# Two query halves at a time in the samples' block, halved key masks, and value products per head in layer 1's memory attention

### Which function is being tuned?

```python
# gated_delta_rule, one chunk (for the samples: the 4 tokens of one sequence)
e = u_i - jnp.einsum('bhck,bhkv->bhcv', w_i, S)
o = jnp.einsum('bhck,bhkv->bhcv', q_i, S) + jnp.einsum('bhij,bhjv->bhiv', qk_i, e)
S = S * d_i[..., None, None] + jnp.einsum('bhck,bhcv->bhkv', k_i, e)

def memory_attention(q, mk, mv):
    s = jnp.einsum('blhd,bmhd->bhlm', q, mk, preferred_element_type=F32) * MEM_HD ** -0.5
    p = jax.nn.softmax(s, axis=-1).astype(mv.dtype)
    return jnp.einsum('bhlm,bmhd->blhd', p, mv)
```

### What does the change do?

In the samples' block the scores, the output products, the maxima and the final copy of the memory attention are made for two units at once, with the products of the two 64-row or 64-column halves alternating; each unit gets its own buffer for turned probabilities. The keys of the samples (`KdS`) and the errors (`e`) are held twice, on rows 0 to 31 and 32 to 63; the key masks (`km`) then hold four sequences on each row half, and `second` alternates between the halves. The order of the steps on TensorE, ScalarE and VectorE is written out by hand. GpSimd makes head 1's masks and the last two gate scalings in the samples' block and no longer in the block before. In layer 1 the order of the score products is 0, 2, 1, 3, and each head's value product writes only its 64 columns of the output instead of all 128.

```diff
-        def unit_scores(pe, u):
+        def pair_scores(pe, c):
+            wait_after(pe, m_x, 2 * c)
             for a in range(2):
-                ins = TE.matmul(pp[j][:, 512 + a * MEM:512 + (a + 1) * MEM], qmT[k, a, c * P:(c + 1) * P], mem_kT[k, 0, a, :], start=True, stop=True)
+                for j in range(2):
+                    k = slice(64 * j, 64 * j + 64)
+                    ins = TE.matmul(pp[j][:, 512 + a * MEM:512 + (a + 1) * MEM], qmT[k, a, c * P:(c + 1) * P], mem_kT[k, 0, a, :], start=True, stop=True)
...
+        def pair_out(pe, c):
+            pe.wait_ge(m_e, 2 * c + 2)
+            wait_after(pe, m_k, c)
             for a in range(2):
                 for m in range(2):
-                    at = a * P + 64 * j
-                    ins = TE.matmul(pp[3][64 * j:64 * j + 64, 512 + a * P:512 + (a + 1) * P], mem_v[:, 0, m, at:at + 64], m_prT[:, 2 * a + m, :],
-                                    start=(m == 0), stop=(m == 1))
+                    for j in range(2):
+                        at = a * P + 64 * j
+                        pT = m_prT[j].rearrange("p (k t) -> p k t", t=P)
+                        ins = TE.matmul(pp[3][64 * j:64 * j + 64, 512 + a * P:512 + (a + 1) * P], mem_v[:, 0, m, at:at + 64], pT[:, 2 * a + m, :],
+                                        start=(m == 0), stop=(m == 1))
...
-            G.tensor_tensor(km[k], bc(KdS[:, h, :], 1, DB), bc(const("col_of")[0:NS, :], 2, P), ALU.mult).then_inc(s_km, 1)
+            G.tensor_tensor(km[k], bc(KdS[:, h, :], 1, DB // 2), bc(const("col_of_halves")[0:2 * NS, :], 2, P), ALU.mult).then_inc(s_km, 1)
...
-                    if c == NC_P - 1:
-                        pool.wait_ge(s_g, 3)
-                        pool.wait_ge(s_w, 1)
-                        sample_masks(0)
-                        sample_masks(1)
-                    else:
+                    if c < NC_P - 1:
                         scale_gate(c)
-                scale_gate(NC_P - 1)
-                scale_gate(NC_P)
+                pool.wait_ge(s_g, 4)
+                pool.wait_ge(s_w, 1)
+                sample_masks(0)
...
-                    for b in range(DB):
-                        ins = TE.matmul(pp[b // 4][:, (b % 4) * P:(b % 4 + 1) * P], km[h % 2][:, b, :], e[:, h, :], start=True, stop=True)
+                    for b in range(DB // 2):
+                        for n in range(2):
+                            k = slice(NS * n, NS * n + NS)
+                            ins = TE.matmul(pp[n][:, b * P:(b + 1) * P], km[h % 2][k, b, :], e[k, h, :], start=True, stop=True)
...
             @block.gpsimd
             def _(pool):
+                sample_masks(1)
                 for h in range(2, DN_H):
                     sample_masks(h)
+                    if h < 4:
+                        scale_gate(NC_P - 3 + h)
...
+                    for n in range(2):
+                        ins = S.activation(e[NS * n:NS * n + NS, h, :], pp[2][o:o + NS, 0:P], ACT.Copy)
...
-                            for h in range(MH):
+                            for h in (0, 2, 1, 3):
                                 j, a = divmod(h, 2)
...
-                            for h in range(MH):
+                            for a in range(2):
                                 for m in range(2):
-                                    ins = TE.matmul(pp[3][:, h * P:(h + 1) * P], mem_v[:, l, m, (h % 2) * P:(h % 2 + 1) * P],
-                                                    prT[:, 2 * h + m, :], start=(m == 0), stop=(m == 1))
+                                    for j in range(2):
+                                        at = a * P + 64 * j
+                                        ins = TE.matmul(pp[3][64 * j:64 * j + 64, a * P:(a + 1) * P], mem_v[:, l, m, at:at + 64],
+                                                        prT[:, 2 * (2 * j + a) + m, :], start=(m == 0), stop=(m == 1))
...
+                        if c < NC_P:
+                            V.tensor_copy(mergedT[:, 6:8, c * P:(c + 1) * P], pp[3][:, 0:2 * P].rearrange("p (a t) -> p a t", a=2)).then_inc(s_k, 1)
+                            return
```

More of the change, by code:

```diff
@@ L64, in shape_constants @@
     parts["col_of"] = (np.arange(P)[:, None] // DS == np.arange(DB)[None, :])
+    parts["col_of_halves"] = (np.arange(P)[:, None] % NS // DS == np.arange(DB // 2)[None, :] + DB // 2 * (np.arange(P)[:, None] // NS))
     pos = np.concatenate([np.arange(SEQ), np.tile(PAST + np.arange(DS), DB)]).astype(np.float32)
@@ L87, in shape_constants @@
     parts["causal"] = np.where(j <= i, 0.0, -BIG)
-    delta = ["lower_big", "upper_neg"] + [f"level{s}" for s in LEVELS] + ["level1T", "upper_s", "lower_s", "same_s", "row_of", "col_of"]
+    delta = ["lower_big", "upper_neg"] + [f"level{s}" for s in LEVELS] + ["level1T", "upper_s", "lower_s", "same_s", "row_of", "col_of", "col_of_halves"]
     parts = {n: parts[n] for n in [n for n in parts if n not in delta] + delta}
@@ L1012, in build @@
         UNITS = 2 * NC_P
-        m_pr, m_prT = [qkT[:, k, 0:SEQ] for k in range(2)], qkT[:, 2, 0:SEQ].rearrange("p (k t) -> p k t", t=P)
+        m_pr, m_prT = [[qkT[:, k + n, 0:SEQ] for n in range(2)] for k in (0, 2)]
         m_stat = sb("unit_stat", [P, 4, UNITS, 2], where=DL)
@@ L1033, in unit_turn, with pair_max @@
             ins.then_inc(m_t, 1)
[L1035 to L1038, removed]
+        def pair_out(pe, c):
+            pe.wait_ge(m_e, 2 * c + 2)
+            wait_after(pe, m_k, c)
             for a in range(2):
                 for m in range(2):
-                    at = a * P + 64 * j
-                    ins = TE.matmul(pp[3][64 * j:64 * j + 64, 512 + a * P:512 + (a + 1) * P], mem_v[:, 0, m, at:at + 64], m_prT[:, 2 * a + m, :],
-                                    start=(m == 0), stop=(m == 1))
-            ins.then_inc(m_o, 1)
[L1046 to L1049, removed]
+                    for j in range(2):
[3 more added lines that the diff above has]
+                                        start=(m == 0), stop=(m == 1))
+            ins.then_inc(m_o, 1)
+        def pair_max(dve, d, c):
+            dve.wait_ge(m_s, c + 1)
+            for u in (2 * c, 2 * c + 1):
+                d(V.tensor_reduce(m_stat[:, 0, u, :], pp[u % 2][:, 512:1024].rearrange("p (h m) -> p h m", h=2), AX, ALU.max))
+                V.tensor_scalar(m_stat[:, 1, u, :], m_stat[:, 0, u, :], -m_scale, None, ALU.mult).then_inc(m_m, 1)
         def unit_norm(dve, d, u):
@@ L1055, in unit_norm, with pair_keep @@
             V.tensor_tensor(v, v, bc(m_stat[:, 3, u, :], 2, MEM), ALU.mult).then_inc(m_p, 1)
[L1057 to L1061, removed]
+        def pair_keep(dve, c):
+            dve.wait_ge(m_o, c + 1)
+            V.tensor_copy(uT[:, 6:8, c * P:(c + 1) * P], pp[3][:, 512:512 + 2 * P].rearrange("p (a t) -> p a t", a=2)).then_inc(m_k, 1)
         def unit_exp(act, u):
@@ L1073, in unit_turned @@
             act.wait_ge(m_t, u + 1)
-            wait_after(act, m_o, u)
-            S.activation(m_prT, pp[2][:, 512:1024].rearrange("p (k t) -> p k t", t=P), ACT.Copy).then_inc(m_e, 1)
+            wait_after(act, m_o, u // 2)
+            S.activation(m_prT[u % 2], pp[2][:, 512:1024], ACT.Copy).then_inc(m_e, 1)
         rows_o = tok[0]
@@ L1094, in build @@
         KbS, VbS = (t[0:NS] for t in head_tiles(x_flat, 3072, 3840))
-        KdS = head_tiles(ring[0], 4096)[0][0:NS]
-        e = KbS
+        KdS = head_tiles(ring[0], 4096)[0][0:2 * NS]
+        e = head_tiles(x_flat, 3072)[0][0:2 * NS]
         wts = sb("w_samples", [P, DN_H, NS], where=DL)
@@ L1182, in build, with scale_gate @@
         qwm = v_rows[:, 2048:3072].rearrange("p (k b n) -> p k b n", k=2, b=DB)
-        km = [toks[0:NS, 1, 2 * k:2 * k + 2, :].rearrange("t c n -> t (c n)")[:, 0:DB * P].rearrange("t (b n) -> t b n", b=DB)
-              for k in range(2)]
+        km = [toks[0:2 * NS, 1, k, 0:DB // 2 * P].rearrange("t (b n) -> t b n", b=DB // 2) for k in range(2)]
+        def scale_gate(c):
+            zv = zs[:ROWS[c], c, :].rearrange("p (h d) -> p h d", d=P)
+            G.tensor_tensor(zv, zv, bc(g_on[:ROWS[c], :], 1, DN_H), ALU.mult)
         def load_state(sp, h):
@@ L1316, in _ @@
             def _(pool):
-                def scale_gate(c):
-                    zv = zs[:ROWS[c], c, :].rearrange("p (h d) -> p h d", d=P)
-                    G.tensor_tensor(zv, zv, bc(g_on[:ROWS[c], :], 1, DN_H), ALU.mult)
+                kept_samples = 0
                 for c in range(NC_P):
@@ L1328, in _ @@
                     if c >= 1:
-                        for dst, src, f in (((KbS, 1, beG), (VbS, 2, beta)), (), ((KdS, 1, ekd),))[c - 1]:
+                        for dst, src, f in (((KbS, 1, beG), (VbS, 2, beta)), (), ((KdS[0:NS], 1, ekd), (KdS[NS:2 * NS], 1, ekd)))[c - 1]:
+                            if c == NC_P - 1:
+                                for g in range(2):
+                                    pool.wait_ge(d_D[g], NC_P)
+                                pool.wait_ge(s_g, kept_samples)
```

(127 more changed lines are left out.)

### Where does the old version spend its time?

One profiled execution on the slowest core, in us unless ns is written; L12 is line 12 of the kernel. 1 busy time (PEld: TensorE's weight loads), 2 busy tenths in 40 slices (PEclk: granted clock), 3 DMA queues, 4 the chain that ended last, 5 costly groups with the idle time before them and its releaser, 6 DMA issues. The chain is left out here.

```text
span 1608.0 us, 22031 instructions
## 1 busy us (share of the span) xinstructions
PE 1378.0 (86%) x8615; PEld 909.2 (57%) x8615; DVE 591.6 (37%) x1412; ACT 354.4 (22%) x943; POOL 222.2 (14%) x223
## 2 busy tenths in 40 slices
PE   6999999898879689978759999999878869998880
PEld 3688876686644555544426675666554355554440
DVE  3355537544621422311126444554341141231115
ACT  2144234242230111110112022234231101111102
POOL 0000000144200022222221001001000012222213
PEclk9999999798969879999988999999889969999996
DMA  9893021413345579999964104016155079999985
GB/s 314 250 211 121 34 85 21 112 41 128 111 166 211 215 267 381 381 391 402 398 235 158 38 1 197 1 66 228 39 205 235 2 302 337 381 396 402 403 320 189
DMA packets 119601, 336.77 MB, mean 209 GB/s; under 512 B 28885, under 2 KB 69437, under 8 KB 94623
## 3 DMA queue, kind: packets, MB, share of 16 engines
q1 hardware_dynamic: 103218, 283.29, 48.7%
q0 software_dynamic: 15040, 47.74, 8.3%
q10 hardware_dynamic: 1248, 4.46, 0.7%
HBM read 305.00 MB, written 46.17 MB: 218 GB/s over the span
## 5 line engine op out<-in xcount | busy, mean ns | idle before, releaser
L2132 PE MATMUL pp<-ring,uT 128*64 128x256 f32 x1728 | 224.9, 402 | 40.0 <-issue 32.6
L2132 PEld LDWEIGHTS pp<-ring,uT 128*64 128x64 f32 x1728 | 122.2, 138 | 134.1 <-issue 66.5
L555 PE MATMUL pp<-uT,ring 128*128 128x272 f32 x576 | 135.2, 393 | 0.9 <-PEq L359 0.9
L555 PEld LDWEIGHTS pp<-uT,ring 128*128 128x128 f32 x576 | 108.2, 190 | 22.0 <-issue 1.0
L1813 PE MATMUL pp<-ring,uT 128*128 128x512 f32 x256 | 114.9, 613 | 4.3 <-PEq L135 4.3
L2171 DVE COPY uT<-pp 128x128 f32<-128x128 f32 x64 | 18.7, 292 | 237.6 <-PE pp L2142 237.6
L2153 PE MATMUL pp<-ring,uT 128*64 128x512 f32 x432 | 101.8, 592 | 1.2 <-ACT uT L2183 1.2
L2177 ACT ACTIVATE uT<-pp 128x128 f32<-128x128 f32 x64 | 17.7, 277 | 368.4 <-PE pp L2132 368.4
L2307 POOL DMA_INDIRECT expert_rows<-uT,row_of_slot x64 | 64.7, 1011 | 239.1 <-ACT uT L2183 239.1
L1813 PEld LDWEIGHTS pp<-ring,uT 128*128 128x128 f32 x256 | 50.2, 197 | 67.8 <-issue 67.8
L2302 POOL DMA_INDIRECT consts<-normed_rows,token_of_slot x64 | 61.0, 954 | 177.6 <-PE pp L2120 145.7
(11 more groups left out here) (613 smaller groups left out, 2210.2 us busy)
## 6 DMA issues: line engine op xcount, KB each, us to landing
ring<-in_w_exp_gate SPq DMA_DIRECT2D x54, 1024.0 KB, 21.7
ring<-in_w_exp_up SPq DMA_DIRECT2D x54, 1024.0 KB, 28.2
ring<-in_w_exp_down SPq DMA_DIRECT2D x54, 1024.0 KB, 28.5
expert_rows<-consts SPq DMA_DIRECT2D x1, 12544.0 KB, 64.1
ring<-in_w_in_a SPq DMA_DIRECT2D x4, 3072.0 KB, 14.9
scaled_rows<-in_w_exp_gate SPq DMA_DIRECT2D x10, 1024.0 KB
scaled_rows<-in_w_exp_up SPq DMA_DIRECT2D x10, 1024.0 KB
scaled_rows<-in_w_exp_down SPq DMA_DIRECT2D x10, 512.0 KB, 23.9
```

Of the source, the lines that this page charges most:

```text
L555: TE.matmul(pp[n % 2][:, at], w[:, j, ct * P:(ct + 1) * P], uT[:, j, t], start=(j == 0), stop=(j == DJ - 1))
L2132: ins = TE.matmul(pp[0][q * SLOTS:(q + 1) * SLOTS, b * 512:b * 512 + 2 * P], xT[b][:, j, :], w[:, :, j, q, :], start=(j == 0), stop=(j == ...
```

### How long did it take before?

| what | us |
|---|---|
| median of three executions | 1611.39 |
| the profiled execution, its own time | 1609.77 |
| its span in the profile | 1608.0 |
| TensorE busy over the span | 1378.0 |
| VectorE, ScalarE, GpSimd busy over the span | 591.6, 354.4, 222.2 |
| samples' block, first matmul to the first instruction of the next block | 381.51 to 438.41 |
| one head's turn in it (first output product of a unit to that of the next, 404.36 to 411.69) | 7.33 |
| layer 1's memory attention, first matmul to that of the next block | 1177.79 to 1221.44 |

### Did it help?

Run time went down by 1.1%.

The kernel after takes 1593.55 us (median of four executions, 1587.69 to 1594.27). Against the kernel before the ratio is 0.9894, with a 95% interval from 0.9849 to 0.9939: about 17 us less of 1611. (The median of before's four executions is 1626.69 us, because two of them took 1642 us; the ratio leaves those two out.) The span of the profiled execution fell from 1608.0 to 1591.3 us.

The account below looks back on a forecast made before the run. The prediction took TensorE to set the samples' block's pace, with VectorE taking over after the change. Gains of 5 (barrier), 12 (samples' block) and 2.5 us (layer 1) sum to 19.5 us, giving 1592 us, range 1583 to 1603.

Parts of the forecast that it names:

- the second: Samples' block: less TensorE work by pairing and alternating halves, plus the fuller start, counted as 12 us; block 45 us, not 57.
- TensorE's saved 13 us: Samples' block: pairing outputs and scores saves some 7 us, the state updates 6 us over six heads.
- VectorE as the new limit: Samples' block: VectorE, over 5 us of work a head plus waits, takes the pace from TensorE; 12 us counted in all.
- The barrier: End of the block before: moving GpSimd's masks (3.3 us) and two gate scalings (3.55 us) away gains 5 us.
- the last state's store: End of the samples' block: it still waits some 5 us for this store to land.
- Layer 1: Its memory attention: value products fall from 2.05 to about 1.1 us, two of four chunks on the path; 2.5 us gained.
- What follows the block only shifts: After the samples' block: what follows starts at a barrier and should only shift in time.
- The way to the other side: Samples' block: 32-row halves do not overlap, waits grow; about 1612 us, no gain, slower if late gate scalings hold up masks.

### Why was the prediction right in its range and wrong in its block?

**The time and its sum.** I forecast 1592 us (1583 to 1603) and a gain of 5 us at the barrier, 12 in the samples' block and 2.5 in layer 1, 19.5 us in all; the kernel takes 1593.55 us and the traces show 16.7 us. The range held. The term that was mis-sized is the second, the samples' block: forecast 12 us, measured 7.33.

**The main cause of the gain** is TensorE's shorter work in the samples' block, which lost 7.33 of its 56.90 us, and the end of the block before, where 5.01 us of waiting for GpSimd went away; 2.48 us of the first trace are layer 1's. TensorE was the limit of the samples' block (51.87 us busy of 56.90). Paired score products cost 1.13 us for two units as they had for one, paired output products 1.09 us as for one, and the state update went from 2.05 to 1.16 us a head. With the state updates' row halves one behind the other in place of alternating, that group took 1.71 us: 0.55 of its 0.89 us come from alternating, and what gave the rest was not tried. For the scores alternating is not what makes the halves overlap: the prediction took its 1.14 us for four score products from layer 1, whose old order has two products of one half and then two of the other, and in the new, alternating order they took 1.13. The Trainium skill's page "TensorEngine Tiling (Array Packing)", in "Key Properties", says that different tiles of the array can load weights and multiply in parallel; the trace agrees.

**The step that failed** is the one in which TensorE's saved 13 us became 12 of the block. I said that VectorE would take over the pace, and gave a part of the gain away for that. I did not ask what TensorE's new waits would do to TensorE. In the written-out order it comes to the turning of unit 4 (the transposes of its probabilities) while VectorE still decays a state: it waits 1.84 us, and right behind that wait the granted clock falls from 1.00 to 0.50 for about 9 us. With that wait filled by products that nobody reads, and everything else as it was, the clock stayed at 1.00, the block took 43.33 us in place of 48.06, and the kernel 1588.35 us in place of 1593. With a ready state update moved ahead of the waiting step, a swap of two lines, the block took 42.77 us and the kernel 1588.67 us. So the change without the fall would have cut the block by 13.6 us (56.90 - 43.33): the saved work was sized well, even low, and 4.7 us of it was given back by the clock. A further 1.5 us between two traces of the same kernel (49.57 and 48.06 us) was the clock at the block's start, low in one and not in the other. Not all of the 13.6 us is saved work either: in the kernel before the block began at 0.50. With only GpSimd's work moved into it, that block began at 1.00 and reached its first transposes 0.8 us earlier (5.60 us after its start in place of 6.38).

**VectorE as the new limit** was half true. In the kernel after it is busy 34.28 of 49.57 us, more than any engine but TensorE. In the kernel with the swapped steps it is busy 35.42 of 42.77 us and TensorE 36.40, so neither alone is the limit; the order in which each waits for the other is.

**The barrier** was right at 5 us for the stage, and the move of GpSimd's work alone gives it: with that part alone put into the kernel before, the stage ahead of the block shrank from 10.84 to 5.83 us. The time did not follow there (ratio 1.0017, from 0.9971 to 1.0063): in its trace TensorE waited 2.09 us for VectorE a few microseconds later, the clock stood at 0.50 for some 10 us behind that, and 1.9 of the 5 us were left after the first turn. By this one trace the step that failed above failed here too: a saving became a wait, and behind the wait the clock fell. I missed that the halved key masks would have given 1.7 us of it anyway. Taken back from the kernel after, the move was worth about 3.5 us (1596.58 against 1593.09, four executions each), and 2.5 us by the two stages of the traces. And the block's end did not wait 5 us for the last state's store, as I had it: the store, issued 5.13 us before the end in the kernel before, was issued 3.97 us before it in the kernel after, and the end came 0.28 us behind VectorE's last copy of the attention's outputs.

**Layer 1**, forecast at 2.5 us, is 2.48 in the first trace, but that is in part luck. In three of six traces with this code (of the kernel after and of variants that leave layer 1 alone) the block took 41.2 us, and in three 43.4 to 43.5 against 43.65 before: with the value products at 1.09 us in place of 2.05, TensorE waits 1.97 us for VectorE ahead of the third chunk's transposes in place of 1.03, and in those three the clock falls to 0.50 behind that wait. Taken together with the stage ahead of it, which was shorter by about as much in just those three, the gain is 1.3 to 2.1 us. The new order of its score products gave nothing (1.14 and 1.13 us).

**What follows the block only shifts** was right within what traces differ by: 739.4 us to layer 1's memory attention before, 739.8 after, and 737.8 to 740.1 over six traces. The way to the other side did not come: no part of the gain was lost to masks that arrive late.

### What carries over to other kernels?

Before shortening the work of an engine that never stops, list the places where it will then wait, and what is ready to run there: the stretch of low clock behind one wait of 1.84 us cost this kernel 4.7 us, and swapping two steps got it back. Put work that no one needs soon behind the last step that others wait for at a barrier; where it goes, look at the engines beside it: here VectorE's work took 34.95 us of the block with the moved work of GpSimd in it and 32.87 without it. And compare stages between traces by landmarks and at the same granted clock, or the price of an edit hides in how long the clock was low.

### What did the runs show of the hardware that was not expected?

A single wait of 1.84 us, after 20 to 25 us of nearly unbroken work at a clock of 1.00, was followed by a fall to 0.50 in all four traces of kernels that leave it unfilled (the kernel after twice, the one with the row halves in order, and the one with GpSimd's move undone). The fall lasted from about 402.7 to 412 us in one and from 405 to 408 in another, where it began some 3 us behind the wait. Where it was filled, or became two waits of 0.43 and 0.80 us, the clock stayed at 1.00 until the block's last waits, at about 412 us. In the kernel before with only GpSimd's work moved, the clock stood at 0.50 for some 10 us behind a wait of 2.09 us. But a wait of this length does not always bring the clock down: 1.97 us in layer 1's memory attention were followed by a fall in three of six traces, and 1.22 us ahead of the samples' block by a low start in one of six. What decides between them was not tried. The Trainium skill's page "TensorE: Matmul & The Clock Gate", in "What's actually happening", names 1.2 and 2.4 GHz as the two levels, which are the 0.50 and 1.00 of the windows.

VectorE stood still beside GpSimd, and GpSimd beside VectorE: a mask operation that takes GpSimd 0.72 us elsewhere took 2.02 at 379.99 us of the kernel after, beside VectorE's decay of a state (the first row below). The other way, between 384 and 388 us, VectorE waited:

```profile
379.99 2.02 POOL L1197 TENSOR_TENSOR qkv_rows<-qkT,consts 128x256 f32<-128x256 f32 x1 [2.73 <-PE pp L1460]
...
385.01 1.80 POOL L1187 TENSOR_TENSOR z_rows<-z_rows,g_on 128x768 f32<-128x768 f32 x1
...
386.34 1.19 DVE L1051 TENSOR_SCALAR unit_stat<-unit_stat 128x2 f32<-128x2 f32 x1
386.78 0.72 POOL L1197 TENSOR_TENSOR qkv_rows<-qkT,consts 128x256 f32<-128x256 f32 x1
387.44 0.68 DVE L1050 TENSOR_REDUCE unit_stat<-pp 128x2 f32<-128x512 f32 x1
```

The scaling of two columns takes 0.17 us elsewhere and 1.19 here, ending as GpSimd's second operation ends (387.50); the reduction from the accumulator behind it takes its usual 0.68. With GpSimd's move undone the same scaling took 0.17 us. The Trainium skill's page "SBUF — State Buffer", in "Who interferes with whom", says that the two engines share one pair of ports under an exclusive lock, held for a whole instruction, and that a reduction never takes it; these rows agree.
